# Sums of squares at the mixer entries: GpSimd's additions and three products in place of eight products

### What does this kernel compute?

```python
def _rmsnorm(x, g):
    xf = x.astype(jnp.float32)
    y = xf * lax.rsqrt(jnp.mean(xf * xf, axis=-1, keepdims=True) + EPS)
    return (y * g.astype(jnp.float32)).astype(x.dtype)
...
        h = _rmsnorm(x, ng[2])
        if kind == 0:
            h, s_new, c_new = _gdn_mixer(h, gdn_S[j], gdn_conv[j], gdn_w_in[j], gdn_conv_w[j], gdn_a_log[j],
                                         gdn_dt_bias[j], gdn_norm_w[j], gdn_w_out[j])
...
        x = x + _rmsnorm(h, ng[3])
```

### Which lines change?

GpSimd adds the squares of tiles 0 to 5 at the three entries, in three additions, before its other work of the stage. TensorE makes one product of ones with that sum and two with the squares of tiles 6 and 7, all behind the last tile. VectorE waits for these products before it writes the history into a buffer that GpSimd's sums use.

```diff
--- before.py
+++ after.py
@@ -459,14 +459,15 @@
 
         sq_sum, sum_step = sem("sq_sum"), sem("sum_step")
         sq_part, sq_total = fbuf[:, 0], fbuf[:, 1, 0, :]
-        pooled = lambda m: sum(s_[0] in ("ffn", "mla") for s_ in subs[:m])
-        summed = lambda q: (q + 1) // 2 + pooled(q // 2 + 1)
-        steps_before = lambda q: 2 * (q // 2) + 3 * pooled((q + 1) // 2)
+        shorter = lambda m: sum(s_[0] in ("gdn", "mlstm") for s_ in subs[:m])
+        summed = lambda q: q + 1
+        steps_before = lambda q: 2 * (q // 2) + 3 * ((q + 1) // 2) - shorter((q + 1) // 2)
 
         def pool_sums(pool, q):
 
-            done, chunks = steps_before(q), range(2, H if q % 2 == 0 else H - 1)
-            pool.wait_ge(sq_ready, squares_before(q) + (2 if q % 2 else H))
+            whole = q % 2 == 0 and subs[q // 2][0] in ("ffn", "mla")
+            done, chunks = steps_before(q), range(2, H if whole else H - 1)
+            pool.wait_ge(sq_ready, squares_before(q) + (H if whole else 2))
             pool.tensor_tensor(sq_part, sq[:, 0:2, :], sq[:, 2:4, :], ALU.add).then_inc(sum_step, 1)
             for j, i in enumerate(chunks):
                 pool.wait_ge(sq_ready, squares_before(q) + i + 1)
@@ -489,13 +490,14 @@
             pe.wait_ge(sq_sum, summed(2 * n))
             pe.matmul(psum[:, enter_bank(n), 0:T], ones, sq_total, start=True, stop=True).then_inc(ss_done, 1)
 
-        def pe_enter_pair(pe, n, i):
-
-            pe.wait_ge(sq_ready, squares_before(2 * n) + i + 1)
-            for k in (2 * i, 2 * i + 1):
-                last = pe.matmul(psum[:, enter_bank(n), 0:T], ones, sq[:, k, :], start=k == 0, stop=k == KC - 1)
-            if i == H - 1:
-                last.then_inc(ss_done, 1)
+        def pe_enter_last(pe, n):
+
+            pe.wait_ge(sq_sum, summed(2 * n))
+            pe.matmul(psum[:, enter_bank(n), 0:T], ones, sq_total, start=True, stop=False)
+            pe.wait_ge(sq_ready, squares_before(2 * n) + H)
+            for k in (2 * H - 2, 2 * H - 1):
+                last = pe.matmul(psum[:, enter_bank(n), 0:T], ones, sq[:, k, :], start=False, stop=k == KC - 1)
+            last.then_inc(ss_done, 1)
 
         def pe_leave_part(pe, n):
 
@@ -716,7 +718,7 @@
             pe.wait_ge(second_lo_ready, n + 1)
             pe_enter_unit(pe, n, outs)
             if subs[n][0] in ("gdn", "mlstm"):
-                pe_enter_pair(pe, n, H - 1)
+                pe_enter_last(pe, n)
 
         def pe_enter_unit(pe, n, outs, last_half_low=None):
 
@@ -736,8 +738,6 @@
                     last = pe.matmul(out, weights[g][0][:, k, c], xn_lo[:, k, :], start=False, stop=k == KC - 1)
                     if k == KC - 1 and (i + 1 == len(outs) or outs[i + 1][0] > g):
                         last.then_inc(unit_used, 1)
-                if subs[n][0] in ("gdn", "mlstm") and k in (4, 6, 7):
-                    pe_enter_pair(pe, n, (4, 6, 7).index(k))
 
         def dve_take_y(dve, n, i):
 
@@ -1926,6 +1926,7 @@
             dve.tensor_copy(mask_r[:], gt("mask"))
             dve.tensor_copy(smask_r[:], gt("smask")).then_inc(sem("g_tabr"), 1)
             once(dve, "g_hist_turned", 1)
+            dve.wait_ge(ss_done, 2 * n + 1)
             for s in range(2):
                 last = dve.memset(cbuf[:, s, :, 0:3], 0.0)
             step(dve.tensor_copy(chist.rearrange("p (a k) t -> p a (k t)", a=2), psum[:, 6:8, 0:288]))
@@ -3829,8 +3830,7 @@
         def _(pool):
             for n, sub in enumerate(subs):
                 here[0] = n
-                if sub[0] in ("ffn", "mla"):
-                    pool_sums(pool, 2 * n)
+                pool_sums(pool, 2 * n)
                 if sub[0] in POOL:
                     POOL[sub[0]](pool, n)
                 pool_sums(pool, 2 * n + 1)
```

### What does the profiler show before the change?

The page is one execution under the profiler, slowest core; times in us unless marked ns, Lnnn a source line. Parts: engine busy times, 40 slices in busy tenths (PEclk is TensorE's granted clock), DMA queues, the critical chain, the costliest instruction groups (busy, mean ns, idle before and its releaser), DMA issues.

```text
span 2535.5 us, 50747 instructions
## 1 busy us (share of the span) xinstructions
PE 2510.6 (99%) x21495; PEld 2410.5 (95%) x21495; DVE 1567.0 (62%) x1965; ACT 1184.5 (47%) x1622; POOL 304.6 (12%) x322
## 2 busy tenths in 40 slices
PE   9999999999999999999999999999999999999999
PEld 8999988999999986799999999999999999979999
DVE  5546967754665555575565556675566549767654
ACT  5434755544444454454354343454454437555443
POOL 1001015100200055010010000210010001052000
PEclk9999999999999999999999999999999999999999
DMA  7546625454554657444455465555455465245543
GB/s 224 166 139 175 183 75 159 150 165 140 188 163 138 189 167 206 139 151 162 149 174 174 141 188 183 149 183 165 144 183 166 139 179 179 86 119 180 166 141 111
DMA packets 425369, 404.23 MB, mean 159 GB/s; under 512 B 27996, under 2 KB 420824, under 8 KB 424888
## 3 DMA queue, kind: packets, MB, share of 16 engines
q1 hardware_dynamic: 420568, 392.44, 49.6%
q0 software_dynamic: 4480, 9.18, 1.2%
q10 hardware_dynamic: 144, 0.07, 0.0%
HBM read 385.25 MB, written 16.39 MB: 158 GB/s over the span
## 4 chain that ended last, share of the span: by engine, by line
PE 96%; DVE 2%; issue 1%; ACT 1%; DMA 0%; SPq 0%; DVEq 0%; ACTq 0%
PE psum L412 25%; PE psum L413 25%; PE psum L414 24%; PE psum L732 2%; PE psum L736 2%; PE psum L733 2%; PE psum L3241 1%; PE psum L1435 1%; PE psum L3254 1%; PE psum L1449 1%; PE psum L514 1%; PE psum L3279 1%; PE psum L1542 1%; PE psum L496 0%; PE psum L1579 0%
## 5 line engine op out<-in xcount | busy, mean ns | idle before, releaser
L392 DVE TENSOR_TENSOR w_lo<-raw,w_hi 128x2048 fp32r<-128x2048 f32 (+3 forms) x361 | 738.1, 2045 | 494.1 <-ACT w_hi L375 493.5
L412 PE MATMUL psum<-xn_hi,w_hi 128*128 128x288 f32 x3296 | 974.2, 296 | 0.9 <-issue 0.3
L413 PE MATMUL psum<-xn_lo,w_hi 128*128 128x288 f32 x3296 | 973.2, 295 | 0.0
L414 PE MATMUL psum<-xn_hi,w_lo 128*128 128x288 f32 x3296 | 969.9, 294 | 0.0
L375 ACT ACTIVATE w_hi<-raw 128x2048 fp32r<-128x2048 f32 (+2 forms) x349 | 597.2, 1711 | 773.4 <-PE psum L414 757.7
L412 PEld LDWEIGHTS psum<-xn_hi,w_hi 128*128 128x128 f32 x3296 | 621.3, 189 | 6.9 <-issue 4.4
L413 PEld LDWEIGHTS psum<-xn_lo,w_hi 128*128 128x128 f32 x3296 | 619.4, 188 | 0.7
L414 PEld LDWEIGHTS psum<-xn_hi,w_lo 128*128 128x128 f32 x3296 | 620.0, 188 | 0.0
L413 PE MATMUL psum<-h_lo,w_hi 128*128 128x288 f32 x1408 | 415.5, 295 | 0.0
L414 PE MATMUL psum<-h_hi,w_lo 128*128 128x288 f32 x1408 | 415.0, 295 | 0.0
L412 PE MATMUL psum<-h_hi,w_hi 128*128 128x288 f32 x1408 | 414.8, 295 | 0.0
(11 more groups left out here) (671 smaller groups left out, 2994.3 us busy)
## 6 DMA issues: line engine op xcount, KB each, us to landing
raw<-w_ffn_up SPq DMA_DIRECT2D x175, 1024.0 KB, 5.1
raw<-w_ffn_down SPq DMA_DIRECT2D x64, 768.0 KB, 4.3
raw<-w_ffn_down SPq DMA_DIRECT2D x64, 640.0 KB, 4.1
raw<-gdn_w_in SPq DMA_DIRECT2D x32, 1024.0 KB, 5.7
raw<-mlstm_w_in SPq DMA_DIRECT2D x12, 1024.0 KB, 5.4
raw<-gdn_w_out SPq DMA_DIRECT2D x8, 1024.0 KB, 5.5
raw<-cache_mla_latent SPq DMA_DIRECT2D x36, 128.0 KB, 3.0
a_split<-cache_mla_latent SPq DMA_DIRECT2D x36, 128.0 KB, 2.8
```

What stands on the lines that cost most here:

```text
L392: dve.tensor_tensor(spread(w_lo[slot(u, i)], u), packed(raw[u % NRAW], u), spread(w_hi[slot(u, i)], u).bitcast(F32), ALU.subtract).then_in ...
L412: pe.matmul(out, wh[:, k, c], hi(k), start=st, stop=False)
L413: pe.matmul(out, wh[:, k, c], lo(k), start=False, stop=False)
L414: last = pe.matmul(out, wl[:, k, c], hi(k), start=False, stop=sp_)
```

### How fast was the old version?

| | before |
|---|---|
| time, median of 3 runs | 2536.78 us (2534.75 to 2537.11) |
| profiled execution, its own time | 2537.2 us |
| its span | 2535.5 us |
| TensorE products busy | 2510.6 us, 99% |
| weight loads busy | 2410.5 us, 95% |
| VectorE busy | 1567.0 us, 62% |
| ScalarE busy | 1184.5 us, 47% |
| GpSimd busy | 304.6 us, 12% |
| chain that ended last | TensorE 96%, VectorE 2%, issue 1%, ScalarE 1% |

### Faster or slower?

About level: a run takes 0.24% more time than it did.

| | before | after |
|---|---|---|
| time, median of 14 runs each | 2536.36 us (2533.69 to 2537.96) | 2542.01 us (2539.15 to 2546.10) |
| ratio | | 1.0024, 95% interval 1.0017 to 1.0032 |
| profiled execution, its own time | 2537.2 us | 2541.12 us |
| its span | 2535.5 us | 2539.4 us |

What follows compares the result with a forecast made beforehand. TensorE was taken to set the time. Matrix memory's 2.1 us plus 0.3 for each of two gated-delta entries made 2.7 us of gain: 2534.2 us, 8 times in 10 between 2531.2 and 2537.0.

Steps and rivals of the forecast that it cites:

- the end of the entry: At each of three entries: tiles and GpSimd's additions end near 238.3 instead of 240.1, next unit about 2.1 us earlier.
- VectorE's cast of 1.06 us that ended with GpSimd's: Gated-delta entry: VectorE's cast at 239.45 lasted until GpSimd's ended, so VectorE would start 0.85 us later.
- The two additions of 4.93 us at another entry: GpSimd's two long additions took 4.93 us elsewhere; begun at 232.3, with the last short one, they end near 238.3.
- What the products are worth: TensorE at the three entries: 0.49 us per product of ones, five fewer save 2.45 us an entry, 7.3 in all.
- The gated-delta stages: Behind the gated-delta entries: VectorE, almost without idle time, takes most back; about 0.3 us remains per entry.
- 0.8 us of slack: Gated-delta stage, fifth unit: low part ready at 266.6, TensorE wants it at about 267.4.
- 0.3 from a shorter wait: Gated-delta stage: a wait of VectorE shortens, which adds 0.3 us to the slack.
- GpSimd's cast of a table: Behind the gated-delta entry: GpSimd's cast moves 0.85 us later behind the sums, and VectorE starts 0.85 us later.
- The way to a longer time: GpSimd's additions take a microsecond more each, gated-delta stages lose 1.6 us each, matrix memory gains only 1: 2539 us.

### Why was the prediction wrong?

It said 2534.2 us, from 2536.78 for the kernel before and 2.7 us of gain; measured were 2542.01 us against 2536.36. Slower by over 0.2% had been given a chance of 0.05. The main cause is that GpSimd's additions stopped VectorE's chain over the tiles, 3.07 us at each of the three entries.

- **The step that failed** is the end of the entry: "GpSimd's two long additions ... end near 238.3 too. So the next unit can start about 2.1 us earlier." It counted the additions as time on GpSimd alone and kept VectorE at 1.3 us a tile beside them. In fact each addition stopped VectorE's chain until it was over: one multiplication of 0.45 us took 1.69, one low part of 0.51 took 1.74, another multiplication of 0.45 took 1.05. The chain ended 3.07 us later at each of the three entries, and TensorE, which lives on that chain, started its next unit 0.87 us later in the gated-delta entries and 1.67 in the matrix-memory entry, not 2.1 earlier. That this is the main cause is shown by two kernels: with the additions put in and all eight products kept in their places, TensorE's next unit came 2.3 us later at every entry and the kernel took 2543.43 us against 2535.82 (VectorE's new wait, 0.85 us in the gated-delta stage, has a part in that); with the additions replaced by memsets, which don't read, and all else as changed, 2532.10.
- **The sign was there to be read.** VectorE's cast of 1.06 us that ended with GpSimd's was used, but only for its delay. The two additions of 4.93 us at another entry, taken as GpSimd's own speed, began inside a low part of VectorE (685.11, 2.28 us) and waited for it: an undisturbed addition takes 1.41 to 1.44 us. And in the kernel before an instruction of VectorE that began inside an addition took 0.93 us instead of 0.51 (442.04; the rows stand in the last section). The prediction asked who makes GpSimd late and not whom GpSimd makes late.
- **What the products are worth** was right: 0.49 us each, 2.45 an entry. With memsets in place of the additions TensorE started its next unit 2.22 us earlier, beside 2.1 forecast. (The forecast's own figures, an entry that ends at 238.3 instead of 240.1 and one product less behind it, come to 2.3.)
- **The gated-delta stages** take part of that back, as forecast, because VectorE has almost no idle time in them: with memsets about 1.0 us of the 2.22 was left at a later low part of the stage. The forecast's 0.8 us of slack and 0.3 from a shorter wait come to 1.1 (the row it used, 264.42 and 2.28 us, ends at 266.70 and not at 266.6, so the slack was 0.7). The same backlog made the change worse: 0.87 us of delay at the first unit became 2.07 later in the stage. What a whole stage keeps is not settled: from chain start to chain start the kernel with memsets gained 2.83 us in one gated-delta stage and 0.63 in the other.
- **GpSimd's cast of a table** behind the entry, forecast to fall 0.85 us later because it stands behind the sums and to delay VectorE's own cast, did not cost that: GpSimd had been done 2.08 us before VectorE's chain released it, and VectorE's cast took 1.06 us in both kernels. The whole loss in the chain lay before it.
- **The way to a longer time**, 2539 us by slower additions, had the wrong engine: GpSimd's two long additions were fast, 1.77 and 1.41 us, and VectorE was slow.

How the 5.65 us spread over the stages is open. The profiles of the two kernels differ by 3.9 us: 1.30 lost from the first gated-delta entry to matrix memory's, 0.21 gained from there to the second gated-delta entry, where each profile has one drop of the granted clock of about 3.4 us, and 2.65 lost from there to the end. Runs whose mean granted clock reads 1.000 differ by 5.1 us, so the drops are a small part of the loss.

### What carries over to other kernels?

Work moved to GpSimd isn't free because GpSimd is idle: while one of its instructions reads SBUF, a VectorE instruction with two operands in SBUF waits until it has ended (0.45 us became 1.69 here), and the wait is recorded as a long instruction, not as idle time. Before such a move, list which VectorE instructions will run beside it and whether they lie on the chain that TensorE waits for; here 2.45 us of TensorE's time per entry were bought with 3.07 us of that chain. Afterwards compare VectorE's busy time at an equal count of instructions, and the maximum of a line's durations with its median.

### What did the runs show of the hardware that was not expected?

GpSimd's kind of instruction decides, not its presence: beside additions a multiplication on VectorE took 1.69 us, beside a memset of 1,152 columns 0.45. The Trainium skill, "SBUF — State Buffer", section "Who interferes with whom", says that a GpSimd instruction that only writes SBUF does not contend with two-input VectorE instructions; the run with memsets agrees.

VectorE's operands decide too. Timelines of VectorE and, last, of GpSimd, kernel before, elsewhere in the program:

```profile
441.18 0.94 DVE L747 TENSOR_SCALAR y<-psum,vec 128x288 f32<-128x288 f32 x2 [2.29 <-ACT sq L762]
442.04 0.93 DVE L593 SCALAR_TENSOR_TENSOR lead<-x,vec,lead 128x288 fp32r<-128x288 f32 x1
442.90 0.51 DVE L593 SCALAR_TENSOR_TENSOR lead<-y,vec,lead 128x288 fp32r<-128x288 f32 x1
...
441.23 1.43 POOL L470 TENSOR_TENSOR fbuf<-sq 128x576 f32<-128x576 f32 x1 [15.23 <-ACT sq L762]
```

The two instructions that read PSUM ran beside the addition at their usual 0.51 us and did not slow it (1.43). The next, with two tensors in SBUF, began inside it and ended 0.31 us behind its end at 442.66; the same form took 0.51 right behind. With one tensor in PSUM and one in SBUF VectorE was not held either: the 14 multiplications `sg<-psum,sg` of the kernel after took 746 to 753 ns, two of them inside an addition (at 471.94, the addition from 471.45 for 1.87 us).

Two waits of TensorE of little over 1 us each were followed by 1.2 GHz in the matrix-memory entry (granted clock 0.59 over 4 us, products 0.24 us apart). The gated-delta entries had waits of the same lengths in that profile, and no such drop; the kernel before had a drop (0.72 over 1546 to 1552 us) without any wait of TensorE over 0.6 us from 1505 us on. What brings a drop about is open.
